# Two chunks' delay for the block copies behind attention units, and the retention heads' rotary tiles turned by TensorE

### Which function is being tuned?

```
# first block: 8 full heads (qa, ka, va, gate za), 12 dilated heads (qb, kb, vb, gate zb),
# 4 memory heads (qm, gate zm, keys/values from mem), three gated projections merged, w_out
proj = rms_norm(x) @ w_in ;  qa, ka, qb, kb = rope(...)
ya = attention(qa, ka, va) * silu(za) ; yb = dilated(qb, kb, vb) * silu(zb) ; ym = memory(qm) * silu(zm)
x  = rms_norm(x + (g_a*(ya @ w_proj_a) + g_b*(yb @ w_proj_b) + g_m*(ym @ w_proj_m)) @ w_out)
# second block: 8 blocks of a gated linear recurrence (lx, lg), 8 retention heads (q, k, v, g), w_out_2, then an FFN
u  = rmsnorm(x); lx, lg, q, k, v, g = split(u @ w_in_2)
y  = concat(rg_lru(conv(lx)) * gelu(lg), silu(g) * groupnorm(retention(rope_2(q), rope_2(k), v)))
h  = x + y @ w_out_2 ; h = h + (silu(u2 @ w_gate) * (u2 @ w_up)) @ w_down, u2 = rmsnorm(h); out = rmsnorm(h)
```

### Which lines change?

A rotary tile's kind gets a fourth entry for the four q and k tiles of the retention heads (qr0, kr0, qr1, kr1). With it they go through TensorE: VectorE's `rotate` ends with the add and `st_ready`, no block transposes and no bounce follow, TensorE transposes `stage` behind its chunk 3 of the next tile, and ScalarE copies banks 4 and 5 to `qrT` or `krT` in `post_job` (chunk 6). GpSimd carries four tiles fewer, and TensorE's scores of a retention head no longer wait for `b_used`, only for `tx_free` as before.

For the tiles that stay with the bounce, `post_job` notes whether the tile in which it stands carries an attention unit. If it does, `use_late` comes at chunk 3 of the next tile, ahead of that chunk's post, and otherwise at chunk 1 as before. So the copies of qa0, ka0, qa1, ka1, qb0, qb1 and qb2 come two chunks later. In the 22-chunk tiles it stands at chunk 9 alone, where it stood at 1 and 9.

```diff
 def through_stage(kind):
-    return kind[0] == "res" and kind[3] != "out" or kind[0] == "mix" and kind[2] == "end"
+    return kind[0] == "res" and kind[3] != "out" or kind[0] == "mix" and kind[2] == "end" or kind[0] == "rope" and len(kind) > 3
 def bounced(kind):
-    return kind[0] in ("turn", "rope", "ffu") or kind[0] == "mix" and kind[2] == "last"
+    return kind[0] in ("turn", "ffu") or kind[0] == "rope" and len(kind) == 3 or kind[0] == "mix" and kind[2] == "last"
...
-                out_ += [dict(w=w_in2, col=c, x="u", post=("rope", qrT[half], 0)),
-                         dict(w=w_in2, col=c + 1024, x="u", post=("rope", krT[half], 0)),
+                out_ += [dict(w=w_in2, col=c, x="u", post=("rope", qrT[half], 0, "by TensorE")),
+                         dict(w=w_in2, col=c + 1024, x="u", post=("rope", krT[half], 0, "by TensorE")),
...
-        def late_in(tile):
-            return 9 if len(chunks(tile)) > 9 else None
+        def late_in(tile, late):
+            return 9 if len(chunks(tile)) > 9 else 3 if late and late[0][1] else 1
...
# GpSimd
-            carry(19, 23)
-            ret_root(0)
-            carry(24, 24)
-            ret_root(1)
-            carry(25, 25)
-            for n in range(2, QUAD):
+            carry(19, 21)
+            for n in range(QUAD):
                 ret_root(n)
...
# ScalarE, post_job
                 elif through_stage(kind):
                     act.wait_ge(tx_done[0], w("j0", 1))
                     src = ps[:, 4 * NW:6 * NW].rearrange("p (c s) -> p c s", s=S)
-                    nc.scalar.activation(mrgT_hi[...], src, ACT.Copy, scale=0.5).then_inc(tx_hi[0], 1)
+                    if kind[0] == "rope":
+                        nc.scalar.activation(kind[1][:, 0:QUAD], src, ACT.Copy).then_inc(tx_free[0], 1)
+                    else:
+                        nc.scalar.activation(mrgT_hi[...], src, ACT.Copy, scale=0.5).then_inc(tx_hi[0], 1)
                 w.count_job(prev)
                 if bounced(kind):
-                    late.append(kind)
+                    late.append((kind, unit))
# ScalarE and VectorE, run
-                    if h in (1, late_in(tile)):
+                    if h == late_in(tile, late):
                         use_late()
...
-                        post_job(prev)
+                        post_job(prev, bool(unit))
# VectorE, rotate
-                last.then_inc(acc_free[par], 1)
-                dve.wait_ge(acc_free[par], w(f"a{par}", 1))
-                link(nc.vector.tensor_tensor(stage[:, :, :], stage[:, :, :], tmp[:, :, :], ALU.add))
+                if by_pe:
+                    link(last)
+                    nc.vector.tensor_tensor(stage[:, :, :], stage[:, :, :], tmp[:, :, :], ALU.add).then_inc(st_ready, 1)
+                else:
+                    ... as before
# TensorE, ret_scores
-                pe.wait_ge(b_used, 23 + 2 * (n // QUAD))
                 pe.wait_ge(tx_free[0], w.n["j0"])
```

More of the change, by code:

```diff
@@ L537, in _ @@
             norm_root(4, R["u2"]["r"])
-            carry(26, 35)
+            carry(22, 31)
             pool.wait_ge(w_used, G_U2 + SLOTS)
             spread(g_row2[:, :], fin2_g, in_g2)
-            carry(36, 36)
+            carry(32, 32)
             norm_root(5, R["out"]["r"])
@@ L657, in post, with post_job @@
                 w.count_post(prev)
-            def post_job(prev):
+            def post_job(prev, unit):
                 if prev is None:
@@ L679, in post_job @@
                     src = ps[:, 4 * NW:6 * NW].rearrange("p (c s) -> p c s", s=S)
-                    nc.scalar.activation(mrgT_hi[:, bass.ds(kind[-1] * QUAD, QUAD)], src, ACT.Copy, scale=0.5).then_inc(tx_hi[0], 1)
+                    if kind[0] == "rope":
+                        nc.scalar.activation(kind[1][:, 0:QUAD], src, ACT.Copy).then_inc(tx_free[0], 1)
+                    else:
+                        nc.scalar.activation(mrgT_hi[:, bass.ds(kind[-1] * QUAD, QUAD)], src, ACT.Copy, scale=0.5).then_inc(tx_hi[0], 1)
                 w.count_job(prev)
                 if bounced(kind):
-                    late.append(kind)
+                    late.append((kind, unit))
             late = []
@@ L689, in use_late @@
                 while late:
-                    kind = late.pop()
+                    kind, _ = late.pop()
                     act.wait_ge(b_in, w.times("b", 64, 1))
@@ L947, in lru_lo, with rotate @@
                                                ALU.mult, ALU.subtract).then_inc(l_lo, 1)
-            def rotate(par):
+            def rotate(par, by_pe):
                 for t in range(NT):
@@ L961, in rotate @@
                                                        sin[:, a][:, None, :].broadcast_to([P, QUAD, 64]), ALU.mult)
-                last.then_inc(acc_free[par], 1)
-                dve.wait_ge(acc_free[par], w(f"a{par}", 1))
-                link(nc.vector.tensor_tensor(stage[:, :, :], stage[:, :, :], tmp[:, :, :], ALU.add))
+                if by_pe:
+                    link(last)
+                    nc.vector.tensor_tensor(stage[:, :, :], stage[:, :, :], tmp[:, :, :], ALU.add).then_inc(st_ready, 1)
+                else:
+                    last.then_inc(acc_free[par], 1)
+                    dve.wait_ge(acc_free[par], w(f"a{par}", 1))
+                    link(nc.vector.tensor_tensor(stage[:, :, :], stage[:, :, :], tmp[:, :, :], ALU.add))
             def turn_blocks():
@@ L996, in post @@
                 if kind[0] == "rope":
-                    rotate(par)
+                    rotate(par, through_stage(kind))
                 if kind[0] == "mix":
@@ L1050, in post_job @@
                     ins.then_inc(tx_free[0], 1)
-                elif through_stage(kind):
+                elif through_stage(kind) and split_job(kind):
                     c = bass.ds(kind[-1] * QUAD, QUAD)
@@ L1465, in _ @@
                 if k == 0:
-                    tiles[0]["need"] = {0: [lambda: pe.wait_ge(b_used, 35)], FC // 2 - 2: [lambda: pe.wait_ge(b_used, 36)]}
+                    tiles[0]["need"] = {0: [lambda: pe.wait_ge(b_used, 31)], FC // 2 - 2: [lambda: pe.wait_ge(b_used, 32)]}
                 prev = chain(tiles, prev)
```

### What did one profiled run look like?

The page is one execution under the profiler, slowest core; times in us unless marked ns, Lnnn a source line. Parts: engine busy times, 40 slices in busy tenths (PEclk is TensorE's granted clock), DMA queues, the critical chain, the costliest instruction groups (busy, mean ns, idle before and its releaser), DMA issues.

```text
span 2254.5 us, 26212 instructions
## 1 busy us (share of the span) xinstructions
PE 2199.5 (98%) x9934; PEld 1817.1 (81%) x9934; DVE 1318.1 (58%) x1655; ACT 1018.1 (45%) x1224; POOL 125.1 (6%) x210
## 2 busy tenths in 40 slices
PE   8999999999999999999999998999999999999997
PEld 6888887877888788888888787778888888888886
DVE  5555656566454645545676888655555555554453
ACT  5534444443443444444544655344444444444443
POOL 0010101011000000000011100000000000100000
PEclk9999999999999999999999999999999999999999
DMA  7675656567754657667577655556777777776663
GB/s 274 190 243 177 203 171 206 187 198 228 218 160 139 204 178 225 202 213 271 183 241 242 212 183 179 186 167 200 219 215 213 230 208 213 225 236 193 194 195 132
DMA packets 225200, 459.40 MB, mean 204 GB/s; under 512 B 15688, under 2 KB 15952, under 8 KB 223696
## 3 DMA queue, kind: packets, MB, share of 16 engines
q1 hardware_dynamic: 211424, 409.85, 58.0%
q0 software_dynamic: 13680, 48.25, 7.0%
HBM read 434.97 MB, written 23.07 MB: 203 GB/s over the span
## 4 chain that ended last, share of the span: by engine, by line
PE 70%; issue 12%; DVE 9%; DMA 5%; ACT 3%; POOL 1%; ACTq 0%; SPq 0%; POOLq 0%; DVEq 0%
PE ps L1379 22%; PE ps L1381 22%; PE ps L1380 22%; DVE w_lo L804 3%; DMA stage<-bounce 3%; DMA bounce<-tmp 2%; ACT w_hi L554 2%; POOL stage L503 1%; DVE tmp L969 1%; PE ps L1244 1%; PE ps L1297 1%; PE ps L1275 1%; DVE tmp L960 1%; DVE stage L964 1%; DVE stage L955 1%
## 5 line engine op out<-in xcount | busy, mean ns | idle before, releaser
L804 DVE TENSOR_TENSOR w_lo<-raw,w_hi 128x1024 fp32r<-128x1024 f32 (+1 forms) x776 | 929.7, 1211 | 768.0 <-ACT w_hi L554 765.6
L554 ACT ACTIVATE w_hi<-raw 128x1024 fp32r<-128x1024 f32 (+1 forms) x776 | 807.7, 1050 | 881.7 <-PE ps L1381 797.4
L1379 PE MATMUL ps<-w_hi,xT_hi 128*128 128x512 f32 x1088 | 430.4, 396 | 4.7 <-DVE w_lo L804 4.7
L1381 PE MATMUL ps<-w_hi,xT_lo 128*128 128x512 f32 x1088 | 424.2, 390 | 0.0
L1380 PE MATMUL ps<-w_lo,xT_hi 128*128 128x512 f32 x1088 | 423.6, 389 | 0.0
L1379 PE MATMUL ps<-w_hi,u2T_hi 128*128 128x512 f32 x704 | 274.0, 389 | 0.0
L1381 PE MATMUL ps<-w_hi,u2T_lo 128*128 128x512 f32 x704 | 273.9, 389 | 0.0
L1380 PE MATMUL ps<-w_lo,u2T_hi 128*128 128x512 f32 x704 | 273.9, 389 | 0.0
L1379 PEld LDWEIGHTS ps<-w_hi,xT_hi 128*128 128x128 f32 x1088 | 204.4, 188 | 48.0 <-DVE w_lo L804 5.8
L1381 PEld LDWEIGHTS ps<-w_hi,xT_lo 128*128 128x128 f32 x1088 | 204.2, 188 | 43.3
L1380 PEld LDWEIGHTS ps<-w_lo,xT_hi 128*128 128x128 f32 x1088 | 204.5, 188 | 40.8
(11 more groups left out here) (230 smaller groups left out, 2260.6 us busy)
## 6 DMA issues: line engine op xcount, KB each, us to landing
raw<-in_w_in SPq DMA_DIRECT2D x368, 512.0 KB, 4.4
raw<-in_w_ffn_gate SPq DMA_DIRECT2D x88, 512.0 KB, 4.3
raw<-in_w_ffn_up SPq DMA_DIRECT2D x88, 512.0 KB, 4.5
raw<-in_w_ffn_down SPq DMA_DIRECT2D x88, 512.0 KB, 4.7
raw<-in_w_out SPq DMA_DIRECT2D x64, 512.0 KB, 4.4
bounce<-tmp POOLq DMA_DIRECT2D x36, 512.0 KB, 3.3
stage<-bounce POOLq DMA_DIRECT2D x144, 128.0 KB, 5.1
raw<-in_w_mem_kv SPq DMA_DIRECT2D x32, 512.0 KB, 5.8
```

The source lines that it names most:

```text
L554: nc.scalar.activation(w_hi[:, s, 0:per], raw[:, s, 0:per], ACT.Copy).then_inc(hi_ready, 1)
L804: nc.vector.tensor_tensor(w_lo[:, s, 0:per], raw[:, s, 0:per], w_hi[:, s, 0:per].bitcast(F32), ALU.subtract)\
L1379: nc.tensor.matmul(bank(2 * par + t), x_hi, w_hi[:, s, k], start=first, stop=False)
L1381: ins = nc.tensor.matmul(bank(2 * par + t), x_lo, w_hi[:, s, k], start=False, stop=last)
```

### How long did it take before?

| | us |
|---|---|
| median of 3 runs | 2260.52 (2259.79 to 2263.63) |
| the profiled execution | 2256.34 |
| its span | 2254.5 |
| around the span | 1.84 |
| TensorE busy | 2199.5 |
| VectorE / ScalarE / GpSimd busy | 1318.1 / 1018.1 / 125.1 |
| granted TensorE clock, mean | 0.996 |

### What happened to the run time?

Faster: a run takes 0.78% less time than it did.

The changed kernel takes 2243.56 us (median of 4 runs, 2241.65 to 2245.19) against 2261.05 for before in the same comparison: ratio 0.9922, 95% interval 0.9908 to 0.9936. Timed once more on another occasion it gave 0.9933 (0.9919 to 0.9946). The prediction was 2246.3, a ratio of 0.9937.

What follows compares the result with a forecast made beforehand. TensorE, busy 2199.5 of 2254.5 us, bounds the kernel; other engines cost only where it stops. Gains of 8.3 and 5.95, 14.2 in all, off the median 2260.52 give 2246.3 us; own range 2244 to 2249.5, 8 in 10 2243 to 2254.

Steps and rivals of the forecast that it cites:

- its bounds, 15.6 and 4.7 + 5.95: Total gain in us: upper bounds of both parts, 15.6; lower bound of the later copies, 4.7, with the retention gain held.
- Part 1: Attention tiles: copies two chunks later move the wait into ScalarE's idle time; gain 8.3 us, bounds 4.7 and 9.1.
- va1, qb2 and kb1: Attention tiles with later copies or late splits: forecast gains of 1.47, 1.00 and 1.72 us.
- kb0 0.69 for 1.00, za1 0.68 for 1.22, kb2 0.78 for 1.10, vb0 0.33 for 0.8: Attention tiles: forecast gains 1.00 in kb0, 1.22 in za1, 1.10 in kb2, 0.8 in vb0.
- hardly add to: Moved copies: a still later landing brings stops back but hardly adds to them, so no loss below the 4.7 bound.
- The hope that vb0's trip gets shorter: Tile vb0: its 13.3 us round trip shortens if weight loads come evenly; gain between 0.4 and 1.58, taken as 0.8.
- Part 2: Retention tiles: four go through TensorE instead of the bounce; gain 5.95 us with 3.7 paid, bounds minus 3.7 and plus 6.5.
- Terms 0.34, 1.25, 0.88, 1.30, 2.18: Forecast gains in us of retention tiles kr0, vr0, gr0, kr1 and vr1, in this order; sum 5.95.
- The price of the transposes (0.93): TensorE in kr0, vr0, kr1, vr1: eight added transposes cost 0.93 us a tile, 3.7 for four.
- TensorE's new work fits into VectorE's gaps: Tiles kr1 and vr1: VectorE, busy 25.40 of 27.44 and 25.50 of 28.32, sets their length, so TensorE's transposes fit.
- rival 4: ScalarE's new wait for the transposes lengthens all four retention tiles; cover 1.3 us, total 2265, chance 4%.
- copies of qbT with waits under 1: ScalarE in attention tiles: sign that the forecast is right, copies of qbT wait under 1 us.

Runs made afterwards that it cites:

- e10: The changed kernel itself run and profiled once more, nothing edited; ratio to before 0.9933.
- e1: The changed kernel with only the seven later copies, the four retention tiles taking the bounce as before; ratio to before 0.9965.
- e3: The changed kernel with TensorE's eight transposes of each of the four retention tiles made twice; kr0 0.84 and vr0 0.90 us longer, no total time given.
- e4: The changed kernel with VectorE's two block transposes kept as dead work in the four retention tiles; kr1 1.30 us longer, no total time given.
- e6: The changed kernel with ScalarE's post ahead of the copy in unit tiles; za1 23.82 us, no total time given.
- e5, e9: The changed kernel with either the seven copies at chunk 2 or every bounce's DRAM write made twice (2349.96 us); the text doesn't say which.
- e7: The changed kernel with all copies of 8-chunk tiles at chunk 3; kb2 and vb0 at 21.76 us, no total time given for this run.

### Why was the prediction right?

- *The size.* 14.2 forecast. The touched tiles gave 6.7 + 6.0 = 12.7 in the first profile and 8.2 + 6.0 = 14.2 in the second (e10). The first timing, 17.5 between the medians, is above both; 14.2 lies just below its interval (14.5 to 20.8 us) and inside that of the second (12.2 to 18.3). So 2243.56 is below the forecast's own range (2244 to 2249.5; its bounds, 15.6 and 4.7 + 5.95, give 2244.9 to 2249.9) and inside the wider one. What the first timing had more isn't located; the profiled execution of before was 4.7 below the median of that comparison, that of the change 1.9. That the second profile gives the forecast's 14.2 to the digit is luck: over the six profiles named below the sum is 13.4 on average.
- *Part 1.* va1, qb2 and kb1 came out within 0.02 of their terms. In the second profile va1 gave only 1.08, its landing 2.41 after the start. The mis-sized terms are those that hang on the landing: kb0 0.69 for 1.00, za1 0.68 for 1.22, kb2 0.78 for 1.10, vb0 0.33 for 0.8. Over the six profiles with these copies at chunk 3 (the change twice, e1, e3, e4, e6) part 1 gives 6.4 to 8.4, mean 7.4, against 8.3. The worst term is kb0: 0.3 on average for 1.00, and a loss in two of the six. By the prediction such a copy is done by 2.8 after the tile's start; in e6 it ended at 4.5. From the end of the block transposes to the copy this trip took 9.6 before, 11.1 in the change and 12.4 in e6. So that a later landing would "hardly add to" the stops was wrong in kb0. The hope that vb0's trip gets shorter failed too: 13.8 before, 13.5 in the change, 13.4 in e10. Of its stop 1.25 was left in the first profile and 0.33 in e10, because there the trip began 1.1 earlier in kb2, whose own copy came before the tile's start.
- *Part 2.* Terms 0.34, 1.25, 0.88, 1.30, 2.18; measured 0.33, 1.27, 0.87, 1.34, 2.23. For kr0, vr0 and gr0 so close a match is in part luck, as these three differ by 0.17 to 0.73 between before and e1, which runs them alike. The price of the transposes (0.93) was confirmed by doubling it (0.84 to 0.90), VectorE's 1.30 by putting it back. Wrong was the reason given for kr1 and vr1, that TensorE's new work fits into VectorE's gaps: it just fits, as the doubled transposes show. I had read VectorE's busy share and not the chain over `y2T_hi`.
- *The waits.* `st_ready` at 9.6 against 12.6 and the copy's end at 15.1 against the forecast's 15.1: the wait of rival 4 had its cover. The forecast's sign "copies of qbT with waits under 1" was just missed in kb1 (1.07), without a cost.
- *Tried, not settled:* how much of the landings' spread comes from weight loads that meet the bounce. e4, e5, e6 and e9 show what a landing costs, not what makes it late. In kb0's trip the last of the four reads took 3.9 us from issue to landing before, 5.5 in the change, 6.0 in e6 and 4.0 in e7. In the change SyncE issues a weight load 0.1 before kb0's start, where before it issued none from 1.5 before the start to 3.9 behind it; but that load stands there in e7 too, so it doesn't decide alone.

### What carries over to other kernels?

A wait at the head of an in-order queue costs what stands behind it, so look at which of that is wanted soon; in kb1, moving the wait behind the split that feeds the next work took the whole stop away without making the awaited thing any faster. The new place has a slack of its own: find from several executions how late the awaited thing may come there, as one profile showed kb0 with a gain and two others with a loss. Work may go back to the busiest engine where another engine's chain sets the stage: price it by the length of a stage that already holds it (0.93 for eight), not by the duration of one, and look for the second chain before spending the gap twice.

### What was not expected of the hardware?

A round trip of 512 KB through DRAM spreads: behind kb0's copy it took 11.1 in one execution of the changed kernel and 10.4 in another, with the same program, and 9.6 before. With the write made twice the landing in kb1 came 6.0 later although a write took 3.3 before, and in the tiles that then stood still longest the granted clock of TensorE fell: 0.89 in va1, against 1.00 in the same tile of the change. The change has such a stretch as well, behind the 4.6 for which TensorE stands before the third tile of w_out_2 (0.93), and so has the kernel before (0.89).
